# A decoder layer on eight cores: first rows loaded together, the layer norm's root on ScalarE, channel sums from PSUM, and two transposes taken through DRAM

**Profile.** How to read it: one execution, slowest core, us unless ns; L and a number is a source line. 1 busy time by engine, 2 the same in 40 slices (tenths; PEclk the granted TensorE clock), 3 DMA queues, 4 the chain that set the end, 5 groups by cost and what they waited for, 6 DMA issues and landing times.

```text
span 2301.0 us, 28404 instructions; the slowest of 8 cores (2276.5 to 2301.0 us)
## 1 busy us (share of the span) xinstructions
PE 1595.1 (69%) x8748; PEld 826.5 (36%) x8748; DVE 973.1 (42%) x1734; ACT 591.6 (26%) x991; POOL 789.3 (34%) x686
## 2 busy tenths in 40 slices
PE   1688247999989989964389999999933233662424
PEld 0345114445444444531144444444411122441221
DVE  1376345543373444945365434434421122336310
ACT  2211034333141132201334322311112223440210
POOL 3354956644440011859476343100112000003110
PEclk9989678999999999986699999999965555556556
DMA  9266031524475456321324355555497668987398
GB/s 177 67 107 104 8 65 38 92 37 74 81 145 77 74 119 166 58 45 27 62 60 64 53 83 113 86 82 81 85 193 118 222 204 232 312 252 130 49 159 127
DMA packets 199109, 249.03 MB, mean 108 GB/s; under 512 B 14874, under 2 KB 176282, under 8 KB 198966
## 3 DMA queue, kind: packets, MB, share of 16 engines
q0 software_dynamic: 134848, 147.93, 40.4%
q1 hardware_dynamic: 64118, 99.30, 13.4%
HBM read 340.44 MB, written 30.66 MB: 161 GB/s over the span
## 4 chain that ended last, share of the span: by engine, by line
PE 50%; DMA 21%; issue 10%; SPq 7%; DVE 5%; POOL 3%; ACT 3%; DVEq 0%; POOLq 0%; ACTq 0%
PE ps L406 42%; SPq L2082 6%; DMA vst<-cv 4%; DMA wbuf<-w_in 3%; DMA xin<-xp 2%; DMA wbuf<-w_up 2%; DMA srs<-S32s 2%; PE ps L458 2%; DMA S32s<-sret 2%; DMA wbuf<-w_dn 2%; DVE yvs L1748 1%; SPq L2060 1%; DMA up<-uc 1%; POOL Ab L1814 1%; PE ps L800 1%
## 5 line engine op out<-in xcount | busy, mean ns | idle before, releaser
L406 PE MATMUL ps<-actT,wbuf 128*128 128x512 bf16 (+1 forms) x2880 | 554.9, 356 | 152.0 <-DVE td L1408 82.2
L406 PE MATMUL ps<-wbuf,actT 128*128 128x512 bf16 (+1 forms) x1664 | 409.6, 399 | 52.9 <-DMA wbuf<-w_in 25.9
L406 PEld LDWEIGHTS ps<-actT,wbuf 128*128 128x128 bf16 x2880 | 256.9, 104 | 441.1 <-issue 185.0
L406 PEld LDWEIGHTS ps<-wbuf,actT 128*128 128x128 bf16 (+1 forms) x1664 | 169.8, 104 | 252.3 <-issue 90.6
L406 PE MATMUL ps<-wbuf,rT 128*128 128x512 bf16 x1024 | 225.0, 381 | 0.0
L1814 POOL TENSOR_TENSOR Ab<-wtab,chant 128x1152 bf16<-128x1152 bf16 x64 | 145.2, 2301 | 72.6 <-PE ps L458 72.6
L1558 DVE TENSOR_TENSOR rT<-ta 128x512 bf16<-128x512 f32 x128 | 100.7, 793 | 132.1 <-ACT ta L1120 132.1
L406 PEld LDWEIGHTS ps<-wbuf,rT 128*128 128x128 bf16 x1024 | 100.3, 98 | 120.2 <-issue 2.2
L1120 ACT ACTIVATE ta<-ps 128x512 f32<-128x512 f32 x128 | 76.4, 597 | 258.4 <-PE ps L406 252.6
L1565 DVE TENSOR_TENSOR merged<-ps,merged 128x512 f32<-128x512 f32 x128 | 88.0, 690 | 106.1 <-PE ps L406 106.1
L800 PE MATMUL ps<-Sbfs,qpad 128*64 128x256 bf16 x128 | 30.4, 419 | 112.1 <-ACT Sbfs L1180 112.1
(11 more groups left out here) (226 smaller groups left out, 2217.7 us busy)
## 6 DMA issues: line engine op xcount, KB each, us to landing
wbuf<-w_in POOLq DMA_DIRECT2D x60, 1024.0 KB, 13.5
wbuf<-w_up POOLq DMA_DIRECT2D x24, 1024.0 KB, 16.4
wbuf<-w_dn POOLq DMA_DIRECT2D x24, 1024.0 KB, 8.4
xin<-xp SPq DMA_DIRECT2D x32, 512.0 KB, 5.5
S32s<-sret SPq DMA_DIRECT2D x16, 1024.0 KB, 7.0
srs<-S32s POOLq DMA_DIRECT2D x16, 1024.0 KB, 5.7
xin<-ck SPq DMA_DIRECT2D x32, 512.0 KB, 5.8
vst<-cv SPq DMA_DIRECT2D x32, 512.0 KB, 5.8
```

What stands on the lines that cost most here:

```text
L406: ins = pe.matmul(out, lhsT(kc), rhs(kc), start=kc == 0, stop=kc == 7)
```

**Old kernel.**

- time, median of 3: 2302.47 us (2301.09 to 2309.34)
- profiled execution: its time / span of the slowest core (3): 2302.63 / 2301.0 us
- spans of the eight cores: 2276.5 to 2301.0 us
- PE busy: 1595.1 us (69%)
- DVE / POOL / ACT busy: 973.1 (42%) / 789.3 (34%) / 591.6 us (26%)
- chain that ended last: PE 50%, DMA 21%, issue 10%, SP's queue 7%, DVE 5%, POOL 3%

**Computes.**

```python
proj = rmsnorm(x, g_mix) @ w_in            # q, k, v, g, GLU input, memory queries, branch gates
# Branch A: rotary q and k, retention in chunks of 128, group norm, times silu(g)
# Branch B, where most of the change lies:
a, gt = split(glu_in, 2)
u = a * sigmoid(gt)
y = depthwise_causal_conv(u, conv_w, width=31) + conv_b
y = standardize(y, over channels) * ln_g + ln_b      # (y - mean) * rsqrt(var + eps)
z = silu(y) @ w_conv_out
# Branch C: cross attention into 256 memory tokens, keys and values from rmsnorm(mem) @ w_mem_kv
x = x + (sum of the gated branches) @ w_out
x = x + relu(rmsnorm(x) @ w_up)**2 @ w_down
```

**Modification.**

- The first tile's eight blocks of rows are loaded into eight separate buffers (the merged output's memory) ahead of other loads, and the memory rows are normed after the first GLU piece instead of first.
- The layer norm's inverse root moves from GpSimd's pow to ScalarE (Ln, then Exp). The root and the shift are kept in a PSUM bank. VectorE does the scaling and the shifting; the shifting was GpSimd's.
- The two channel sums read one operand from PSUM: the convolution's output with its bias added on the way, and squares that ScalarE writes over that bank.
- u and z are turned through DRAM: one store, a wait for it, and four loads, instead of 16 transfers inside SBUF. The copy of z into its final order moves from VectorE to ScalarE.
- The g stage waits for the store of z instead of its turn.
- In the feed-forward, ScalarE squares and VectorE multiplies by the sign test on the PSUM bank, which VectorE then frees.

```diff
@@ tensors in DRAM
+    scr_u = nc.dram_tensor("scr_u", [8, 128, PH, NP], BF16, kind="Internal").ap()
+    scr_z = nc.dram_tensor("scr_z", [8, 128, PH, NP], BF16, kind="Internal").ap()
@@ tensor_program
-        for c in range(2):
-            norm_T(("mem", c))
...
             glu(0)
+            if u == 0:
+                for c in range(2):
+                    norm_T(("mem", c))
             glu(1)
...
-                    b, s, v = bank(key, d_out, *P, "lnvar")
+                    b = 7
+                    s, v = fixed_bank(b, key, d_out, *P, "lnadd", 15)
...
-            pe.wait_ge(d_out.s, d_out.at(*P, "z", 7))
+            pe.wait_ge(a_out.s, a_out.at(*P, "zT", 7))
...
-                    b, s, v = bank(key, a_out, *key)
+                    b, s, v = bank(key, d_out, *key)
@@ scalar_program
-        first = [("mem", 0), ("mem", 1)] + [("p", 0, "h", c) for c in range(NC)]
-        for i, key in enumerate(first):
-            square_x(key)
-            if i:
-                turned(first[i - 1], memT if i <= 2 else actT)
-        turned(first[-1], actT)
+        for c in range(NC):
+            act.wait_ge(hld[c].s, hld[c].at("all"))
+            square(("p", 0, "h", c), merged[:, c, :])
+            if c:
+                turned(("p", 0, "h", c - 1), actT)
+        turned(("p", 0, "h", NC - 1), actT)
...
+                    act.wait_ge(d_out.s, d_out.at(*P, "accS", cc, gp))
+                    act.activation(PS[BANK[P + ("cv", cc, gp)]], flat(yv[:, g:g + 2, :]), AF.Square).then_inc(
+                        a_out.s, a_out.hit(*P, "y2", cc, gp))
...
+            act.wait_ge(d_out.s, d_out.at(*P, "lnvar"))
+            act.activation(lnr, lnv, AF.Ln, bias=col(C_EPS)).then_inc(a_out.s, a_out.hit(*P, "lnln"))
+            act.wait_ge(a_out.s, a_out.at(*P, "lnln"))
+            act.activation(lnps[:, 0:NP], lnr, AF.Exp, scale=-0.5).then_inc(a_out.s, a_out.hit(*P, "lnroot"))
+
+            def z_turned(kc):
+                act.wait_ge(zld[kc % 2].s, zld[kc % 2].at(u, kc))
+                act.activation(zT[:, kc, :].rearrange("p (n c) -> p c n", c=PH), zc[kc % 2], AF.Copy).then_inc(
+                    a_out.s, a_out.hit(*P, "zT", kc))
...
                 for c in range(NC):
                     value(j, c)
                     if j == 0:
-                        for i in ((6, 7), (8, 9), (10,), (11,), (12,), (13,), (14,), (15,))[c]:
+                        for i in ((6, 7), (8, 9), (10, 11), (12, 13), (14, 15), (), (), ())[c]:
                             swish(i)
+                        if c >= 1:
+                            z_turned(c)
...
-                    act.activation(t, PS[BANK[key]], AF.Relu).then_inc(a_out.s, a_out.hit(*key))
+                    act.activation(t, PS[BANK[key]], AF.Square).then_inc(a_out.s, a_out.hit(*key))
@@ vector_program
-                        dve.tensor_tensor(flat(accS), flat(accS), flat(yv[:, g:g + 2, :]), ALU.add).then_inc(
-                            d_out.s, d_out.hit(*P, "accS", cc, gp))
...
+                            ins = dve.scalar_tensor_tensor(accS[:, gi, :], ps[:, gi * NP:(gi + 1) * NP], bias, accS[:, gi, :],
+                                                           ALU.add, ALU.add)
...
-                        dve.tensor_tensor(flat(accQ), flat(accQ), tar(P + ("y2", cc, gp)), ALU.add).then_inc(
-                            d_out.s, d_out.hit(*P, "accQ", cc, gp))
+                        dve.tensor_tensor(flat(accQ), ps, flat(accQ), ALU.add).then_inc(d_out.s, d_out.hit(*P, "accQ", cc, gp))
...
+            def normed(i):
+                y = yv[:, 2 * i:2 * i + 2, :]
+                dve.tensor_tensor(y, y, lnps[:, 0:NP].unsqueeze(1).broadcast_to([128, 2, NP]), ALU.mult).then_inc(
                     d_out.s, d_out.hit(*P, "lnmul", i))
+                dve.wait_ge(d_out.s, d_out.at(*P, "lnmul", i))
+                dve.tensor_tensor(y, y, lnps[:, NP:2 * NP].unsqueeze(1).broadcast_to([128, 2, NP]), ALU.add).then_inc(
+                    d_out.s, d_out.hit(*P, "lnadd", i))
...
-                    dve.tensor_tensor(rT[j // 2 % 2][:, j % 2 * 4 + m, H(hf)], tar(key), tar(key), ALU.mult).then_inc(
-                        d_out.s, d_out.hit(*key))
+                    dve.scalar_tensor_tensor(rT[j // 2 % 2][:, j % 2 * 4 + m, H(hf)], PS[BANK[key]], 0.0, tar(key), ALU.is_gt,
+                                             ALU.mult).then_inc(d_out.s, d_out.hit(*key))
@@ gpsimd_program
         loads(1)
+        pool.dma_start(out=wtab, in_=taps).then_inc(tapld.s, tapld.hit("all"))
+        pool.wait_ge(const.s, const.at("all"))
+        for c in range(NC):
+            root(("p", 0, "h", c), 0, NI["p", 0, "h", c])
         loads(3)
         for c in range(2):
             root(("mem", c), 0, NI["mem", c])
+        tap_matrices(0, 0)
+        tap_matrices(0, 1)
...
-                            pool.tensor_scalar(lnr, lnv, EPS, None, ALU.add).then_inc(p_norm.s, p_norm.hit(*P, "lnve"))
-                            pool.tensor_tensor(lnr, lnr, col(C_NHALF).broadcast_to([128, NP]), ALU.pow).then_inc(
-                                p_norm.s, p_norm.hit(*P, "lnr"))
...
-            def norm_add(i):
...
                     if j == 0:
-                        pool.wait_ge(zld[c % 2].s, zld[c % 2].at(u, c))
+                        pool.wait_ge(zst[c % 2].s, zst[c % 2].at(u, c))
@@ sync_program
+        for c in range(1, NC):
+            first_rows(c)
...
+                sp.dma_start(out=scr_u[cc], in_=uc[cc % 2]).then_inc(ust[n % 2].s, ust[n % 2].hit(u, cc))
+                sp.wait_ge(ust[n % 2].s, ust[n % 2].at(u, cc))
                 for r in range(PH):
-                    for g in range(4):
-                        sp.dma_start(out=up[s][32 * r:32 * r + 32, g, 8:8 + NP],
-                                     in_=uc[cc % 2][32 * g:32 * g + 32, r, :]).then_inc(upld[s].s, upld[s].hit(u, cc))
+                    sp.dma_start(out=up[s][32 * r:32 * r + 32, :, 8:8 + NP],
+                                 in_=scr_u[cc, :, r, :].rearrange("(g p) n -> p g n", g=4)).then_inc(
+                        upld[s].s, upld[s].hit(u, cc))
...
+                sp.dma_start(out=scr_z[kc], in_=zp[:, 4 * kc:4 * kc + 4, 0:NP]).then_inc(zst[kc % 2].s, zst[kc % 2].hit(u, kc))
+                sp.wait_ge(zst[kc % 2].s, zst[kc % 2].at(u, kc))
                 if kc >= 2:
-                    sp.wait_ge(d_out.s, d_out.at(*P, "z", kc - 2))
-                for c in range(PH):
-                    for g in range(4):
-                        sp.dma_start(out=zc[kc % 2][32 * g:32 * g + 32, c, :],
-                                     in_=zp[32 * c:32 * c + 32, 4 * kc + g, 0:NP]).then_inc(
-                            zld[kc % 2].s, zld[kc % 2].hit(u, kc))
+                    sp.wait_ge(a_out.s, a_out.at(*P, "zT", kc - 2))
+                for g in range(4):
+                    sp.dma_start(out=zc[kc % 2][32 * g:32 * g + 32, :, :],
+                                 in_=scr_z[kc, :, g, :].rearrange("(c p) n -> p c n", c=PH)).then_inc(
+                        zld[kc % 2].s, zld[kc % 2].hit(u, kc))
```

More of the change, by code:

```diff
@@ L42 @@
 C_NHALF = 88
+C_EPS = 89
 class Count:
@@ L270, in program @@
     constb = counter("const_cast", 16)
+    tapld = counter("taps_cast", 16)
+    hld = [counter("first_rows_loaded%d" % c, 16) for c in range(NC)]
+    ust = [counter("u_kept%d" % i, 16) for i in range(2)]
+    zst = [counter("z_kept%d" % i, 16) for i in range(2)]
+    const2 = counter("conv_const_loaded", 16)
+    const3 = counter("retention_const_loaded", 16)
     sconst = counter("sample_const_loaded", 16)
@@ L276, in program @@
     rowld = counter("gain_row_loaded", 16)
+    growld = counter("mem_gain_row_loaded", 16)
     kvst = counter("memkv_stored", 16)
@@ L341, in fixed_bank @@
         return (before[0].s, before[0].at(*before[1])) if before else (mm.s, 0)
+    ALL, SEVEN = (0, 1, 2, 3, 4, 5, 6, 7), (0, 1, 2, 3, 4, 5, 6)
     LOW = (0, 1, 2, 3)
@@ L348, in program @@
     for u in range(NTILES):
-        XL += [("p", u, "h", c) for c in range(NC)] + [("p", u, "x", c) for c in range(NC)]
+        XL += [("p", u, "h", c) for c in range(NC) if u] + [("p", u, "x", c) for c in range(NC)]
     XI = {k: i for i, k in enumerate(XL)}
-    NL = [("mem", c) for c in range(2)]
+    NL = []
     for u in range(NTILES):
-        NL += [("p", u, "h", c) for c in range(NC)] + [("p", u, "f", c) for c in range(NC)]
+        NL += [("p", u, "h", c) for c in range(NC)]
+        NL += [("mem", c) for c in range(2) if u == 0]
+        NL += [("p", u, "f", c) for c in range(NC)]
     NI = {k: i for i, k in enumerate(NL)}
@@ L452, in conv @@
                     key = P + ("cv", cc, gp)
-                    b, s, v = bank(key, d_out, *key)
+                    b, s, v = bank(key, d_out, *P, "accQ", cc, gp)
                     if v:
@@ L521, in token_group @@
                 key = P + (name, j, c)
-                b, s, v = bank(key, *free)
+                b, s, v = bank(key, *free, ids=SEVEN if (name, j) == ("v", 0) else ALL)
```

(105 more changed lines are left out.)

36 lines of the change are left out of this document (6 added, 30 removed).

**Forecast.** TensorE was taken to bound most of a tile, except three stretches where it waits: layer norm with z's turn 130 us, sums 25, start 30, together 185; 2302 - 185 gives 2117, predicted as 2115 us, between 2070 and 2180 us.

**After the run.** Faster: a run takes 6.2% less time than it did.

The changed kernel takes 2155.84 us (median), where the kernel before took 2301.78 us on the same chip; the ratio of the means is 0.938, with a 95% interval of 0.932 to 0.944. By the medians that is 146 us less; 185 us were forecast.

A forecast was written before the change was run, and what follows sets the result against it.

The forecast's parts named there:

- finishing the layer norm: Layer norm and the turn of z in each tile: TensorE waits there; 130 us less in two tiles.
- the channel sums and u's turn: SBUF-only additions take 2,320 ns, with a PSUM operand 690 ns; with fewer transfers of u, 25 us for both tiles.
- the start: Before the first GLU matmul: loads side by side bring it from 81 to about 50 us, 30 us less.
- z's turn: After the layer norm: SP's 128 small transfers, 65 us, delay the g stage; through DRAM, 48 us for eight pieces, partly covered.
- The root: Layer norm: GpSimd's pow, 41.2 us a tile, holds scaling, silu and z's turn; on ScalarE it costs a few microseconds.
- The term for both: Root and z's turn together: 65 of the 108 us idle in a tile gained, 130 us in two.
- The feed-forward: Feed-forward: stays bound by TensorE; no gain counted.
- The strongest way to the other side: 32 turns through DRAM take some 20 us each, holding tiles about 320 us each: about 2340 us; slower given 0.04.

**Why the prediction held, and why its gain was too large.**

The forecast was 2115 us, 185 us less: 130 us from finishing the layer norm, 25 us from the channel sums and u's turn, 30 us from the start. The kernel came to 2156 us, 146 us less, inside the range. The main cause was named in advance: the stretch of each tile in which the layer norm is finished and z is turned, where TensorE waited. With the layer norm's root put back on GpSimd and z's turn put back inside SBUF, the two parts of the run that hold a layer norm (from tile 0's sums to tile 1's, and from there to the sample stage) took 57.8 and 58.9 us more on the median core, 117 us of the 153 us that it gained. The root alone is 79 us of them, the largest single cause.

- The root: right, and the larger part. The pow took 41.2 us a tile; Ln and Exp, with a table load, take 2.2 us. With the pow alone put back the two parts took 40.3 and 38.3 us more. The prediction let the scaling and z wait behind the pow. The traces show that it stopped TensorE earlier: GpSimd's rotary adds, which free the buffers of the q block, stood behind it. TensorE's longest wait from the q block to the first gate block in the kernel before is on the VectorE line that fills these buffers:

```profile
PE ps L406 <- DVE td L1408: 40.7, 1, 40.7
```
  It is 40.2 us with the pow put back; as changed, the longest wait there is 15.7 us, on another line.
- z's turn: right in kind. A small wait stays in the changed kernel, as forecast, and going through DRAM gained 16.8 and 18.5 us a tile, net of what the new copies on ScalarE cost; with these moved as well it is 34 and 35 us.
- The term for both was mis-sized: of 108 us that the prediction held to be idle in a tile it counted 65, and 57 to 59 were gained. TensorE's busy time in that stretch of tile 0 was put at 75 us from the number of blocks. The trace before has it (length, busy time of PE, PEld, DVE, ACT and POOL, granted TensorE clock, DMA share, GB/s):

```profile
212.51:395.24 182.73, 93.90 (x462) 45.81 (x460) 82.65 (x128) 49.89 (x97) 122.80 (x72) 0.75 0.28 49
```
  TensorE was busy for 93.9 of 182.7 us, so 89 us were idle, and after the change 37 of 126.6 us. The prediction put what stays down to z's pieces, 6 us each. From the third on their stores do follow one another at 4.6 to 6.6 us in tile 0, but that is not what held TensorE most. The change also moved the copy of z from VectorE to ScalarE, 2.5 us for each of eight, between the evictions of v that TensorE waited for; moving only these copies behind the retention chunks took 17 and 16 us off the two parts. This step, which engine's order the added work joins, was missing.
- The sums and u's turn were the largest miss: 25 us were counted, 5 us show on the median of cores 4 to 7, and with both put back the kernel took 2154 us, no slower. The premise, that the additions get faster, was right. VectorE's lines in the GLU and convolution of tile 0, before and then after (count | busy us, mean ns | idle before, releaser):

```profile
L1376 DVE TENSOR_TENSOR accQ<-accQ,ta 128x512 f32<-128x512 f32 x13 | 37.2, 2859 | 0.0
L1369 DVE TENSOR_TENSOR accS<-accS,yv 128x512 f32<-128x512 f32 x13 | 20.2, 1553 | 0.1
```
```profile
L1405 DVE SCALAR_TENSOR_TENSOR accS<-ps,cvp,accS 128x256 f32<-128x256 f32 x30 | 13.1, 477 | 0.8
...
L1415 DVE TENSOR_TENSOR accQ<-ps,accQ 128x512 f32<-128x512 f32 x15 | 10.3, 687 | 2.2 <-ACT ps L1024 1.9 <-DVE accS L1405 0.3
```
  The additions fell from 2,859 to 687 ns and from 1,553 to 2 x 477 ns on average, which saves VectorE over 30 us a tile. But the prediction took VectorE's time for TensorE's. In tile 0 before, up to the sums, TensorE waited for this work only so long (core 3):

```profile
PE ps L458 <- DMA up<-uc: 8.4, 1, 8.4
PE ps L406 <- DVE accQ L1376: 5.8, 1, 5.8
PE ps L406 <- DVE uc L1332: 3.2, 1, 3.2
```
  These 17.4 us are gone after, but waits for weight blocks stand in their place (23.9 us as changed, 8.5 us with the sums and u's turn put back, core 5 of both): the load behind the longest of them took longer (15.9 against 12.0 us, medians of the cores; why is not shown), and TensorE got to the q block's weights earlier. In tile 1 TensorE now waits 9.3 us for the sum of squares (core 5), which holds the convolution's PSUM bank.
- The start: 30 us were forecast, 28.9 us show by the sums of tile 0 with the start put back and 27 us at the end on the median core. That the size fits is in part luck: the first GLU matmul was to come about 30 us earlier, at 50 us, and came 49 us earlier on the slowest core (31.9 against 80.8 us), but some 18 us of it were lost before the sums, to weights that come late and to the memory rows that are now turned there. On the slowest core 17 to 20 us are left.
- The feed-forward stayed bound by TensorE, as forecast: its last 1,024 matmuls of tile 1 take 222.2 us in the chain of waits, where they took 223.5 us. No run takes this part of the change alone.
- The strongest way to the other side, some 20 us for each turn through DRAM, did not come: on the slowest core a turn of z took 6.0 to 13.8 us from its store to its last load, one of u 5.4 to 16.6 us. Only the first turn of u in tile 1 came near, with 19.0 us; its store alone took 14.1 us, beside two table loads of 512 KB each and weight blocks.

**What to carry to other kernels.**

A long instruction on an engine that works in order costs twice: what needs its result waits, and so does everything unrelated that is queued behind it; look for the second in the waits of the engine that bounds the kernel, under another engine's name. When work moves to an engine off the critical path, look at what stands behind it in that engine's order: eight copies of 2.5 us that nothing needed soon cost 17 us a tile in front of evictions, and behind the retention chunks no wait of TensorE on them shows. Size a term by the waits of the engine that bounds the stage, not by another engine's busy time: over 30 us saved on VectorE a tile were worth some 5 us in both tiles together.

**What the runs showed of the hardware.**

GpSimd's pow on 128x256 f32 took 41.17 us, in the kernel before and again when it was put back; its addition of a constant on the same tile took 0.87 us.

VectorE's addition of 128x512 f32 with both inputs in SBUF took 676 to 691 ns where no tap instruction of GpSimd ran beside it (16 of the 30 additions of squares before, core 3). It took 2,600 ns in 11 cases, each beside a tap instruction that had begun 0.5 us earlier and ended 0.55 us before the addition did, and 10.0 us in three cases, beside four tap instructions in a row. With an input in PSUM all 30 took 680 to 692 ns, 24 of them beside tap instructions. So the price of an SBUF-only addition, 2,320 ns on average before, is that of its neighbour and not its own. The Trainium skill's page "SBUF — State Buffer" (section "SBUF: two separate sides") states that a VectorE instruction with two SBUF inputs and a GpSimd instruction that reads SBUF exclude each other for a whole instruction. The trace agrees for the 2,600 ns; that an addition stayed back behind four instructions, 10.0 us, is more than the waiting for one.
